# A chunk's rows and constants loaded at other points, and a large memset cut in three

## What was changed

In stage A the ten loads of the first chunk's constants (about 1.1 MB: `wdec` 384 KB, `mask` 256, `wiclr` 192, `lvl` 160, `trip` 64.5, `w1` 32 and small ones) leave their place ahead of the first group's jobs, and are issued at the third job of the third group (`JOBS` index 28). The load of the first chunk's rows (832 KB) goes from the fifth job of the last group (index 69) to its 24th (index 88), behind the issue of the last weight slab. In stage B the one memset of the whole `m3` on VectorE (128x9216) becomes three: a third of one half (128x1536) at its old place, the same third of the other half at the end of turn 0's masked copies, both on VectorE, and the other two thirds on GpSimd in turn 2. VectorE's wait for stage B's own constants goes from turn 0 to turn 1. `job0(g)` is `13 g`, `used(i)` is `65 + i`, `NSLAB` 38, `NST` 13, `NWRAW` 4, `NPRE` 14, `done(n)` is `n + 1`.

```diff
--- before.py
+++ after.py
@@ -248,13 +248,14 @@
                 sp.dma_start(dst[:], io[name]).then_inc(cons, 16)
             for i in range(2, 10):
                 load_w(i)
-            for dst, name in ((first.kk, "kk"), (first.ka, "ka"), (first.bicl, "bicl"), (first.hsel, "hsel"), (first.wdec, "wdec"),
-                              (first.trip, "trip"), (first.mask, "mask"), (first.lvl, "lvl"), (first.w1, "w1")):
-                sp.dma_start(dst, io[name]).then_inc(first.first_in, 16)
-            sp.dma_start(first.wiclr[64:P], io["wiclr"]).then_inc(first.first_in, 16)
             for j, (s, g) in enumerate(JOBS):
                 t0, n = GROUPS[g]
-                if j == job0(NG - 1) + 4:
+                if j == job0(2) + 2:
+                    for dst, name in ((first.kk, "kk"), (first.ka, "ka"), (first.bicl, "bicl"), (first.hsel, "hsel"), (first.wdec, "wdec"),
+                                      (first.trip, "trip"), (first.mask, "mask"), (first.lvl, "lvl"), (first.w1, "w1")):
+                        sp.dma_start(dst, io[name]).then_inc(first.first_in, 16)
+                    sp.dma_start(first.wiclr[64:P], io["wiclr"]).then_inc(first.first_in, 16)
+                if j == used(0) + NSLAB - NST - NWRAW + 2:
                     sp.wait_ge(ss_done, done(NG - 1))
                     for b in range(2):
                         sp.wait_ge(stored[b], landed(n_stored(NST - 2 + (NST - 2 + b) % 2) - 1))
@@ -670,7 +671,7 @@
         turn = {e: m.sem(f"turn_{e}") for e in ("pe", "act", "dve", "pool")}
         S = {x: first.S[x] if x in first.S else m.sem(x) for x in (
             "const_set zeroed m3z hb tw tg tz ld z a ss ssc rn rb rt kq sq tha ic f km kn al re bt be ke rkp "
-            "c ep em vt vts bet bets ket kets bonus bonc ah am pht plt t2t t2u t2 t2s p1 xm tp tpt tc ttc ttd nr rr nt ttf "
+            "m3p c ep em vt vts bet bets ket kets bonus bonc ah am pht plt t2t t2u t2 t2s p1 xm tp tpt tc ttc ttd nr rr nt ttf "
             "s0c x xs u us o ow mean nmean oc sqo var veps rs onr lw bv lb onb ds dsa sn g og ot oh ol "
             "pdiff pmm plh pll sgm fd").split()}
         block = m.start(spent)
@@ -845,6 +846,9 @@
                         low_part(t, g, n)
                 if q >= 0:
                     carry_state(q, u2, n2)
+                if t == 2:
+                    for w in (0, 2):
+                        pool.memset(m3[:, :, :, w], 0.0).then_inc(S["m3p"], 1)
                 if outputs and n:
                     pool.wait_ge(S["onr"], done(fx(q)))
                     pool.tensor_tensor(on[0:n2], on[0:n2], lnw[0:n2], ALU.mult).then_inc(S["lw"], 1)
@@ -1059,7 +1063,7 @@
         def _(dve):
             dve.memset(st[:, 0], 0.0).then_inc(S["zeroed"], 1)
             dve.memset(zeros[:], 0.0).then_inc(S["zeroed"], 1)
-            dve.memset(m3[:], 0.0).then_inc(S["m3z"], 1)
+            dve.memset(m3[:, 0, :, 1], 0.0).then_inc(S["m3z"], 1)
             dve.wait_ge(first.first_in, landed(NEARLY_IN - 1))
             dve.wait_ge(S["hb"], done(2))
             dve.wait_ge(S["zeroed"], done(1))
@@ -1085,8 +1089,12 @@
                     dve.tensor_tensor(tok(be, n), tok(be, n), seg(em[:, u], n, 1), ALU.mult).then_inc(S["be"], 1)
                     dve.tensor_tensor(tok(ar[:, u, :, 0], n), tok(kn, n), seg(ep[:, u], n, 0), ALU.mult).then_inc(S["al"], 1)
                 if t == 0:
+                    dve.wait_ge(S["m3z"], done(0))
+                if t == 1:
                     dve.wait_ge(cons, landed(NCONST - 1))
-                    dve.wait_ge(S["m3z"], done(0))
+                    dve.wait_ge(S["m3z"], done(1))
+                if t == NPRE:
+                    dve.wait_ge(S["m3p"], done(1))
                 if n:
                     for h in range(steps(t)):
                         if h == 10 and outputs:
@@ -1122,6 +1130,8 @@
                     if full(t):
                         dve.wait_ge(S["bonus"], done(fx(t)))
                         dve.tensor_copy(bon[0:n, u], pC[0:n, 0, 384:384 + H]).then_inc(S["bonc"], 1)
+                    if t == 0:
+                        dve.memset(m3[:, 1, :, 1], 0.0).then_inc(S["m3z"], 1)
                     for l in levels(n):
                         for g in range(3):
                             hs = slice(4 * g, 4 * g + 4)
```

## The computation

```python
proj  = rmsnorm(x) @ W_in          # r|k|v|decay|iclr|gate columns (token-shifted), pooling input, 2 gates
mixed = ps + (ps_prev - ps) * mu_shift
def step(s, inp):                  # RWKV-7 recurrence, 12 heads of 64, over all positions
    r_t, w_t, k_t, v_t, kk_t, a_t = inp
    sa = einsum('bhvk,bhk->bhv', s, -kk_t)
    s = s * w_t + sa * (kk_t * a_t) + v_t * k_t
    return s, einsum('bhvk,bhk->bhv', s, r_t)
merged = gate_r * ((norm(o) + bonus) * g @ W_bA) + gate_p * (pool_mix(u) @ W_bB)
x = x + rmsnorm(merged @ W_out);  x = x + rmsnorm(swiglu(rmsnorm(x)))
```

## The kernel as it stood

| | value |
|---|---|
| median time | 1555.55 us |
| profiled execution, its own time | 1557.37 us |
| its span, slowest core (core 0) | 1555.4 us |
| spans of the 8 cores | 1537.6 to 1555.4 us |
| mean granted clock, core 0 | 0.939 |
| PE busy | 1341.4 us (86%) |
| VectorE busy | 1008.4 us (65%) |
| ScalarE busy | 670.6 us (43%) |
| GpSimd busy | 406.7 us (26%) |
| bytes moved by DMA | 113.33 MB, mean 73 GB/s |

### Its profile

How to read it: one execution, slowest core, us unless ns; L and a number is a source line. 1 busy time by engine, 2 the same in 40 slices (tenths; PEclk the granted TensorE clock), 3 DMA queues, 4 the chain that set the end, 5 groups by cost and what they waited for, 6 DMA issues and landing times. The chain is left out here.

```text
span 1555.4 us, 34020 instructions; the slowest of 8 cores (1537.6 to 1555.4 us)
## 1 busy us (share of the span) xinstructions
PE 1341.4 (86%) x14149; PEld 1216.3 (78%) x14149; DVE 1008.4 (65%) x1986; ACT 670.6 (43%) x1268; POOL 406.7 (26%) x313
## 2 busy tenths in 40 slices
PE   5979999999868888888888888888786779899996
PEld 5979999998857677777676777777675659799996
DVE  4656545569447777777778787777766337577742
ACT  4211110123336566566656565666435214454531
POOL 1100000047513434333434343324253420200001
PEclk8979999999978999999999999999998759899998
DMA  5721221245320000000000000010100047255650
GB/s 166 217 73 60 82 68 51 71 127 175 121 87 2 23 24 24 24 24 24 4 22 24 24 24 24 24 35 2 39 8 1 8 140 222 82 203 176 209 171 29
DMA packets 81447, 113.33 MB, mean 73 GB/s; under 512 B 13520, under 2 KB 64976, under 8 KB 81296
## 3 DMA queue, kind: packets, MB, share of 16 engines
q1 hardware_dynamic: 81296, 111.16, 23.6%
HBM read 92.53 MB, written 18.61 MB: 71 GB/s over the span
## 5 line engine op out<-in xcount | busy, mean ns | idle before, releaser
L1133 DVE TENSOR_TENSOR b_x<-b_pB,f_space 128x512 f16<-128x512 f32 (+1 forms) x246 | 158.0, 672 | 63.3 <-PE b_pB L1495 62.6
L63 PE MATMUL a_pp<-a_xh,a_wh 128*128 128x280 f32 (+1 forms) x512 | 164.2, 321 | 11.0 <-DVE a_raw L454 5.3
L65 PE MATMUL a_pp<-a_xh,a_wl 128*128 128x280 f32 (+1 forms) x512 | 161.3, 315 | 0.0
L64 PE MATMUL a_pp<-a_xl,a_wh 128*128 128x280 f32 (+1 forms) x512 | 161.2, 315 | 0.0
L1755 DVE TENSOR_TENSOR c_wl<-k_masked,c_wh 128x1024 fp32r<-128x1024 f32 (+1 forms) x76 | 99.2, 1308 | 43.7 <-ACT c_wh L1712 41.7
L1495 PE MATMUL b_pB<-b_t,b_ph 128*128 128x128 f16 (+1 forms) x984 | 94.8, 219 | 35.3 <-DVE b_x L1133 10.1
L1712 ACT ACTIVATE c_wh<-k_masked 128x1024 fp32r<-128x1024 f32 (+1 forms) x76 | 85.5, 1128 | 81.4 <-PE c_pb L65 30.0
L63 PE MATMUL a_pp<-f_xh,a_wh 128*128 128x384 f32 (+1 forms) x312 | 103.4, 331 | 11.8 <-DVE a_wl L228 11.3
L1495 PEld LDWEIGHTS b_pB<-b_t,b_ph 128*128 128x128 f16 (+1 forms) x984 | 59.4, 97 | 66.1 <-ACT b_t L967 28.4
L63 PEld LDWEIGHTS a_pp<-a_xh,a_wh 128*128 128x128 f32 x512 | 98.9, 193 | 14.2 <-DVE a_xl L405 5.0
L463 DVE SCALAR_TENSOR_TENSOR a_out<-a_dif,a_mu,a_raw 128x384 f32<-128x384 f32 (+2 forms) x85 | 80.7, 950 | 45.1 <-DMA s_fm<-a_out 36.9
(11 more groups left out here) (324 smaller groups left out, 3958.0 us busy)
## 6 DMA issues: line engine op xcount, KB each, us to landing
k_masked<-in_w_ffn_in SPq DMA_DIRECT2D x44, 512.0 KB, 3.8
a_wraw<-in_w_in SPq DMA_DIRECT2D x38, 512.0 KB, 4.7
f_space<-s_fm SPq DMA_DIRECT2D x14, 832.0 KB, 5.1
k_masked<-in_w_ffn_out SPq DMA_DIRECT2D x16, 704.0 KB, 5.3
s_fm<-a_out SPq DMA_DIRECT2D x52, 192.0 KB, 2.0
f_space<-in_xT SPq DMA_DIRECT2D x16, 384.0 KB, 8.1
s_fm<-a_out SPq DMA_DIRECT2D x33, 128.0 KB, 1.8
k_masked<-in_w_branch SPq DMA_DIRECT2D x8, 512.0 KB, 6.3
```

Source lines behind the costliest of these rows:

```text
L63: pe.matmul(out, lhs[0], rhs[0], start=first, stop=False)
L64: pe.matmul(out, lhs[0], rhs[1], start=False, stop=False)
L65: return pe.matmul(out, lhs[1], rhs[0], start=False, stop=last)
L1133: dve.tensor_tensor(x16[0:n, hs, 0:n], bank(pB, g % 2, n), lb, ALU.mult).then_inc(S["xm"], 1)
```

## A guess before measuring

It took the chain as not simply TensorE work, but time lost before TensorE's nearly always busy 200 us as staying lost. Terms -5 + 1 - 2.5 + 1.3 + 0.5 = -4.7 us gave 1550.5 us, between 1544.5 and 1556.

## On the chip

The kernel needs nearly the same time, 0.34% less.

The changed kernel takes 1550.57 us (median of 20 runs) against 1556.17 us for the kernel before, measured beside it in 20 runs; the ratio is 0.9966, 95% interval 0.9956 to 0.9976, so about 5.3 us faster (0.0034 x 1556). Medians here are of all runs; the ratios, and the means of core spans further down, leave out runs in which one die ran at a lower clock.

A forecast was written before the change was run, and what follows sets the result against it.

The forecast's parts named there:

- Last group: First chunk's rows land near 413 us, where GpSimd began on them before 412; the sums that follow come about 1 us later.
- freeing the weight stream: In the last group, moving the rows' load out of the way of the weights was said to bring no gain.
- First group: Constant loads ahead of the first store delay VectorE and later TensorE's second-group sums; moving them takes 5 us off.
- the 7.75 us wait for a store: First group: VectorE's wait before writing its output buffer, laid to the ten constant loads filling the DMA engines.
- Start of the recurrence: Start of stage B: memset shrinks from 7.74 to 1.3 us, VectorE then waits for exponentials; gain about 2.5 us, not 6.4.
- the end of GpSimd's scaled keys: Start of stage B: said to come at 464.2 us anyway, against 466.18 us for TensorE's first product.
- The second piece: VectorE's second part of the memset, in turn 0 of stage B, gives back up to 1.3 us.
- Turn 2: GpSimd's pieces of the memset in turn 2 of stage B cost about 0.5 us.

## Review

### Why the prediction was right, and which of its steps were wrong

The forecast was 1550.5 us and the measured time 1550.57, but two terms were wrong by about 4 us each, in opposite directions, and cancelled: 5 us were taken off for the constants, where 0.8 are measured, and 1 us was added for the rows, where 2.9 are gained. That the number came out this close is luck.

The main cause of the gain is that the load of the first chunk's rows left the first half of the last group. Its 832 KB went into the DMA queue all at once at the fifth job, ahead of the small stores of VectorE's results. They delayed these stores in two ways. SyncE was held on the issues behind the load (on core 0 it took 2.71 us to issue a weight slab and 2.80 us to issue a store), and the stores issued behind it landed late: the slowest took 5.6 to 9.2 us from issue to landing by core, 3.5 to 5.3 after the change. From the end of VectorE's write to the landing of both its stores, the slowest job took 9.9 us in the mean of the cores before and 5.2 after. VectorE has two output buffers, waited for those stores (6.2 us in the mean of the cores, 1.0 after), fell behind, and TensorE, which can run six banks ahead, later stood still for want of an evacuated one: between 345 and 405 us its idle time fell from 4.6 to 1.8 us, and what fell is its waits for VectorE, from 3.8 to 0.3 us.

The stretch that shows it runs from TensorE's sums of squares for the last group to its sums for the first chunk's head (its decays, key norms and rates). With the load moved away it took 96.8 us (whole change), 96.9 (memset left whole) and 97.0 us (load moved alone). With the load at the old place it took 100.3 us (kernel before), 100.0 (only the constants moved) and 99.1 us (only the memset cut). With a second load beside it, it took 102.9 us, and with the same bytes in 13 pieces, one for each job, 96.2 us. That is 2.9 us of about 5.3, shown by taking the burst away, doubling it and spreading it. With the second load the stores were late by their issue and not by slower landings: SyncE was held for 6.92 us on a slab's issue on core 0, and the slowest store took 4.8 to 6.3 us from issue to landing.

The Trainium skill, "DMA: Bandwidth & Descriptors", section on queues, rings and completion order, says that each DMA engine consumes the descriptors of one issuing engine's ring in order; by that rule stores behind a burst land late. The traces agree: before, on core 0, the two stores issued behind the load landed 5.5 and 6.0 us after issue, those of the job at 327 us 1.7 and 1.5 us.

Point by point:

- Last group. The prediction charged 1 us for rows that come later and said "I see no gain from freeing the weight stream". This step failed, with the wrong sign: -2.9 us. It asked what freeing the weight stream would give TensorE, and not what VectorE waited for. VectorE's 37.9 us of work in 40 between 360 and 400 us looked like a limit of its own; it was a backlog from a wait 20 us earlier, and after, without that wait, VectorE has only 27.1 us of work in those 40. Nor did the late rows cost anything in the mean: TensorE's wait for GpSimd ahead of the head's sums was 1.3 to 2.9 us by core before and is 0 to 3.0 us after; over three kernels each it is 1.9 us with early rows and 2.1 with late ones. A late landing does cost something on single cores: with the rows alone moved they landed 8.9 us after issue on core 3, GpSimd waited 3.66 us for them there and TensorE 6.1 us.
- First group. The term of 5 us for the constants was mis-sized: 0.8 us by the means over the cores (92.3 against 91.5 us over eight traces), 3.5 us on the one core whose rows were read. The step that failed is what the 7.75 us wait for a store was laid to, the constants; that wait is still 8.17 us after. It is for the second store, which in both kernels stands behind four loads of the next group's x (1.5 MB) and a slab, and which landed 12.69 us after issue with the constants ahead and 12.35 us without on core 0 (11.1 and 12.3 us in the mean of the cores). That x and the slab hold it is read from the order of issues and landings (after, the slab lands at 56.22 us and the store at 56.81), and was not tried. What went with the constants is an earlier wait, of 3.14 us for the first store; but as the later wait grew, VectorE's waits for stores in the first 80 us fell by only 1.3 us in the mean (12.9 us in five kernels, 11.6 in three). And of 4.9 us of issuing only 2.7 were won on core 0, 1.4 in the mean of the cores: SyncE's first store moved from 43.68 to 40.98 us, since the weight load ahead of it has to wait for its buffer.
- Start of the recurrence. From stage B's start to the first masked copy 2.6 us were won (16.7 to 14.1) where 2.5 were forecast for a memset shortened by 6.4. That VectorE would then wait for the exponentials came true: it waits 5.27 us for them. But the prediction took the end of GpSimd's scaled keys as fixed, and it wasn't. In every kernel that product starts 8.15 us into stage B; beside the long memset it takes 4.4 us, beside the short one 1.83, so it ends 2.6 us earlier too. The 2.5 us were not limited by it: TensorE's first product waits for VectorE's, before and after. The second piece costs 1.3 us (37.0 to 38.3 us to the next exponentials), as forecast.
- Turn 2. GpSimd's two memsets take 2.66 us each and push its key squares back. In turn 2 that shows: 46.0 us for the whole change and 45.8 with the memset part alone, 44.8 before (means of the cores, from one chunk's exponentials to the next). The three turns together take 135.0 and 134.2 us, 134.2 before, so the forecast of 0.5 us isn't contradicted, nor is it resolved. On core 2 after, timeline of turn 2:

```profile
556.78 5.26 POOL L851 MEMSET k_masked<- 128x3072 f32 x2
562.00 1.47 POOL L881 TENSOR_TENSOR f_space<-f_space 128x768 f32<-128x768 f32 x1
563.64 1.47 POOL L885 TENSOR_TENSOR f_space<-f_space 128x768 f32<-128x768 f32 x1 [0.17 <-POOL f_space L881]
...
565.16 1.50 PE L1463 MATMUL f_pD<-f_space 128*128 128x2 f32 x12 [1.09 <-POOL f_space L885]
```

  Here TensorE's head sums wait 1.09 us for the squares behind the memsets.

Summed from what was measured: -0.8 (first group) - 2.9 (last group) - 2.6 + 1.3 (start of stage B) = -5.0 us, against 5.3 measured (3.7 to 6.8 by the interval). The size of the constants' part stays open within about 1 us. The 1.3 us of the start of stage B rest on the stretches alone: the times don't resolve them, as the kernel with both loads moved and the memset whole has a ratio of 0.9958 (0.9937 to 0.9979) against 0.9966 (0.9956 to 0.9976) for the whole change, and from the start of stage B to the end the traced executions take 1102.8 us before and 1102.9 after, each known to 1.0 to 1.5 us.

### What to carry to other kernels

Where small stores and large loads share one issuing queue, a load that nobody needs yet can hold up an engine that waits for its output buffer (here 2.9 us for 832 KB); put it where no store stands close behind it, or cut it in pieces between the stores. When an engine looks fully busy, look at the stretch before: it may be catching up from a wait, and then the wait is the price. Before blaming one transfer for a full queue, list what stands behind it in the order of issue, since the next one may hold the same waiter just as long.

### What the runs showed of the hardware

The delay is by the burst, not by the bytes: 832 KB in one load cost 2.9 us of the last group, and 13 loads of 64 KB in the same stretch nothing that shows (96.2 us against 96.9 with the rows moved). Part of it falls on the issuing engine: behind one such load the longest issue on SyncE took 2.6 us in the mean of the cores, behind two of them 4.7, and 1.6 with the pieces. A memset of fp32 runs at nearly the same rate on VectorE and GpSimd: 9216 elements per partition in 7.74 us and 1536 in 1.34 us on the first, 3072 in 2.66 us on the second.

At the start of stage B after the change, VectorE's product at 447.45 us takes 2.27 us beside GpSimd's at 447.08 us, and the one of the same shape after it, at 449.64 us, takes 0.95 us. Before the change they took 2.26 and 0.95 us, so this doesn't explain the gain. The Trainium skill, "SBUF — State Buffer", section on who interferes with whom, states that a VectorE instruction with two inputs from SBUF contends with a GpSimd instruction that reads SBUF; the rows agree. GpSimd's product there took 4.40 us before, where VectorE's long memset ran beside its first 2.1 us, and 1.83 us after (core 0; 4.4 in all six kernels with the whole memset, 1.83 in both with the short one). What of VectorE's work held it was not tried.
